# Three layers on one core: the output copies of the sparse attention on one engine, its rope on GpSimd, and a later place for two small steps

## The chip, the cores and the metric

The kernel runs on one core of a Trainium2 chip. The metric is the device time of one execution in microseconds (us), smaller is better; three executions were timed.

## What is computed

Two layers of a transformer and one of differential attention over 256 tokens of width 1024, all in float32. Layer 1 (`ab_layer`) mixes a top-k attention and a forget-gate attention, layer 2 (`c_layer`) is a sparse attention with three branches, each followed by an MLP with squared ReLU; layer 3 is `diff_attention_layer`. The change lies in the attention of layer 2. With 256 tokens its window of 512 covers all keys, and all four blocks of 64 keys are selected, so that two of its branches are plain causal attentions over two sets of keys:

```python
def nsa_mixer(q, k_cmp, v_cmp, k_sel, v_sel, k_win, v_win, gate_logit, ...):
    ...
    gates = jax.nn.sigmoid(gate_logit.astype(jnp.float32)).reshape(b, s, g, C_HPG, N_BRANCH)
    ...
        s_s = jnp.einsum('bqghd,bgqkd->bghqk', qb, k_g) * scale
        p_s = masked_softmax(s_s, valid_s[:, :, None]).astype(v_g.dtype)
        o_s = jnp.einsum('bghqk,bgqkd->bqghd', p_s, v_g)
        ...
        s_w = jnp.einsum('bqghd,bkgd->bghqk', qb, kw) * scale
        p_w = masked_softmax(s_w, valid_w).astype(vw.dtype)
        o_w = jnp.einsum('bghqk,bkgd->bqghd', p_w, vw)
        out = gb[..., 0:1] * o_c + gb[..., 1:2] * o_s + gb[..., 2:3] * o_w

def c_layer(u, w_in, b_gate, pe_k, pe_v, wk1, wk2, wv1, wv2, w_out, cos, sin):
    ...
    q = partial_rope(q.reshape(b, s, C_HEADS, HEAD_DIM), cos, sin)
    ...
    o = nsa_mixer(q, kc, kv(vc), ks, kv(vs), kw, kv(vw), gl + b_gate, pe_k, pe_v, wk1, wk2, wv1, wv2)
    return o @ w_out
```

There are 16 heads in two groups. Branch c attends over compressed keys, and is put together apart from the loop that is told of here.

## The kernel before

Each engine has its own list of instructions, written out by hand; they run in the order of that list and meet through counting semaphores. Weights stream in as 270 units of 128 x 1024, each of which ScalarE rounds (`wh`) and VectorE turns into a remainder (`wl`), a "split"; TensorE then makes three products a tile. That is most of the kernel.

In the middle stands the attention loop of layer 2. Step n is head n (0 to 15), with both plain branches. A step passes through these stages, and `DEEP` = 3 turns lie between its scores and its transposes:

- **scores** (TensorE, L1185) into a bank of `pair` (128 queries by 2 x 128 keys) and one of `acc` (128 by 2 x 256), two of each in rotation;
- **peaks** (VectorE, L2027, four instructions): mask and row maximum, negated, into one of three `probs` buffers;
- **exponentials** (ScalarE, L1501, four), with their sums;
- **reciprocal** of the sums (VectorE, L2406, in `inverted`);
- **weighing** (GpSimd): a small product with the gates (L1944) and two large ones on `probs` (L1923);
- **transpose 0 and 1** (TensorE, L984, three matmuls each) into the bank `ptp`. The first is copied out by ScalarE (`p_first`, L1489), the second by VectorE (`p_second`, L2057). The second transpose waits for the first one's copy, the next step's first for the second one's;
- **mix** (TensorE, L1198, eight matmuls) into the one bank `misc`;
- **copy of `misc`** (`c_kept(n)`, L1709 on ScalarE, L2411 on VectorE) into `o_tok` or `Y`. It raises `s_scaled`.

The mix of step n waits until all copies up to n-1 are counted in `s_scaled`. In turn `it` of the loop, TensorE does transpose 0 of step it-3, scores of step it, transpose 1 of step it-3 and the mix of step it-4. From turn 16 the mix comes ahead of transpose 1. VectorE's turn is: in even turns the copy of step it-5; the reciprocal of step it-2; `p_second` of step it-3; peaks of step it; and extras (a split in three turns, query remainders L2305, the compressed branch). ScalarE's turn is: in odd turns the copy of step it-5; `p_first` of step it-3; exponentials of step it-1; extras. The last two copies stand behind the loop.

TensorE has more in some turns: turn 3, 4, 7 and 8 the scores of the compressed branch (L1206, L1211), turns 3 and 5 four transposes of queries (L420), turn 14 four of the compressed probabilities (L1249), turns 16 and 17 part of the outputs' transposition (L1259, L1263).

The second half of the queries (eight heads) gets its rotary embedding (rope) on VectorE in turn 2 (L531 to L534), and is needed by the query transposes of turns 3 and 5. A rope is four products into a temporary, a difference and a sum.

Of the kernel before, what the change touches and what calls it, by code (L numbers as in the profile page):

```python
# [9 lines left out]
ACT = mybir.ActivationFunctionType  # L10
# [4 lines left out]
SEQ = 256  # L15
# [46 lines left out]
GW = 512  # L62
# [25 lines left out]
G_AB, G_QI, G_QA, G_KV, G_QB, G_KB, G_VB, G_ABO, G_C, G_CO, G_L = 0, 1, 2, 3, 5, 6, 7, 8, 10, 14, 16  # L88


def left(g):

    return g - min(max(g - G_ABO, 0), 2) - min(max(g - G_CO, 0), 2)
# [10 lines left out]
DEEP = 3  # L104
# [102 lines left out]
def program(nc, x, stream, consts_d, cols_d, rows_d, sel_d, out):  # L207
    with ExitStack() as ctx:  # L208
# [15 lines left out]
        Y = sb("Y", [P, T, AB_IN])  # L224
# [38 lines left out]
        misc = ctx.enter_context(nc.psum_tensor("misc", [P, 512], F32))  # L263
# [11 lines left out]
        ev_act, ev_dve = sem("ev_act"), sem("ev_dve")  # L275
# [16 lines left out]
        s_turned, s_copied, s_mixed = sem("s_turned"), sem("s_copied"), sem("s_mixed")  # L292
        s_coef, s_scaled, s_weighed = sem("s_coef"), sem("s_scaled"), sem("s_weighed")
        cmp_scored, parts_added = sem("cmp_scored"), sem("parts_added")
        q_roped, dve_mid = sem("q_roped"), sem("dve_mid")
# [41 lines left out]
        def heads_of(ap, n):  # L337
            return ap.rearrange("p t (h d) -> p t h d", h=n)
# [185 lines left out]
        def rope(eng, chain, ap, heads, tmp, done=None):  # L524

            x1, x2 = ap[:, :, :, 0:HALF], ap[:, :, :, HALF:ROPE]
            c, s = rope_tab(C_COS, heads), rope_tab(C_SIN, heads)
            n = T * heads * HALF
            tv = [tmp[:, k * n:(k + 1) * n].rearrange("p (t h d) -> p t h d", t=T, h=heads)
                  for k in range(4)]  # L530
            chain.link(*[eng.tensor_tensor(tv[k], a, b, ALU.mult)  # L531
                         for k, (a, b) in enumerate(((x1, c), (x2, s), (x2, c), (x1, s)))])
            both = [eng.tensor_tensor(x1, tv[0], tv[1], ALU.subtract),
                    eng.tensor_tensor(x2, tv[2], tv[3], ALU.add)]  # L534
            if done is None:
                chain.link(*both)
            else:
                for ins in both:
                    ins.then_inc(done, 1)
# [54 lines left out]
        vaf = va[:, :, :].rearrange("p t d -> p (t d)")  # L594
# [86 lines left out]
        STEPS_AB = A_HEADS // 2 + B_HEADS // 2  # L681
        FOX = B_HEADS // 2
        STEPS_C = C_HEADS
# [46 lines left out]
        def c_out(n):  # L730


            if n < HPG:
                return o_tok[:, n // 4, n % 4 * SEQ:(n % 4 + 1) * SEQ]
            c0 = C_IN + n % 4 * SEQ
            return Y[:, (n - HPG) // 4, c0:c0 + SEQ]
# [734 lines left out]
        def _(act):  # L1471
# [231 lines left out]
                for rows in own(g):  # L1703
                    s_.activation(c_keys(g, 0)[rows, :, :], src, ACT.Copy).then_inc(q_hi, 1)

            def c_kept(n):

                act.wait_ge(s_mixed, STEPS_AB + n + 1)
                s_.activation(c_out(n), misc[:, 0:SEQ], ACT.Copy).then_inc(s_scaled, 1)  # L1709

            for it in range(1, STEPS_C + DEEP):
                if it >= DEEP + 2 and it % 2 == 1:
                    c_kept(it - DEEP - 2)
                if 0 <= it - DEEP < STEPS_C:
                    p_first(STEPS_AB + it - DEEP)
                if it - 1 < STEPS_C:
                    exponentials(STEPS_AB + it - 1)
                if it in CO_HIGH:
                    split(U_CO + CO_HIGH.index(it))
                if it in (STEPS_C, STEPS_C + 1):  # L1720
                    act_turn_block(act, 4, ccs=(it - STEPS_C,))
                if it == 1:
                    evac(act, G_C + 3, U_CQ2 + 4, 0, Y[:, 0, CQ + GW:CQ + 2 * GW], rr(N_A1), GW)
                if it in (4, 6):
                    q_high(it // 2, Z_C + it // 2 + 1)
                if it == 11:
                    act.wait_ge(dve_mid, 3)
                    s_.activation(pc[:, :], pc[:, :], ACT.Exp).then_inc(act_prep, 1)
            act.sem_inc(z_act, 2)
            c_kept(STEPS_C - 2)  # L1730
            output_and_turn(U_CO, 5, G_MLP1)
            mlp(FT, U_M1, N_M1, 6, G_L0)

# [139 lines left out]
        def _(pool):  # L1873
# [65 lines left out]
            g.memset(gvr, 0.0).then_inc(pool_const, 1)  # L1939
            pool.wait_ge(dve_prep, 6)  # L1940
            for it in range(STEPS_C):
                s_ = STEPS_AB + it
                pool.wait_ge(s_coef, s_ + 1)
                pc_.link(g.tensor_tensor(c_stat(cf, s_), c_stat(rs, s_),  # L1944
                                         gate_t[:, :, 1:3, it].rearrange("p t b -> p b t"), ALU.mult))
                weighed(s_, cf)
# [50 lines left out]
        def _(dve):  # L1997
# [69 lines left out]
            def output_and_turn(g, u0, b, gain, last_scaled):  # L2067
                split(u0 + LEAD)
                last_scaled()
                for uu in (1, 2):  # L2070
                    split(u0 + uu + LEAD)
                    dve_turn_block(dve, b - 1, ccs=(uu + 1,))
                split(u0 + 3 + LEAD)
                residual_group(g, u0, 4, 0, ahead=False)
                for uu in range(4, 8):
                    split(u0 + uu + LEAD)
                    if uu in (5, 6):
                        dve_turn_block(dve, b, gain, (uu - 5,), KD)
                residual_group(g + 1, u0 + 4, 4, 1, ahead=False)
                dve_turn_block(dve, b, gain, (2, 3), KD)  # L2080
# [322 lines left out]
            def inverted(st):  # L2403

                dve.wait_ge(s_exped, 2 * st + 2)
                v_.reciprocal(c_stat(rs, st), c_stat(su, st)).then_inc(s_coef, 1)  # L2406

            def c_kept(n):

                dve.wait_ge(s_mixed, STEPS_AB + n + 1)  # L2410
                v_.tensor_copy(c_out(n), misc[:, 0:SEQ]).then_inc(s_scaled, 1)  # L2411

            for it in range(STEPS_C + DEEP):
                if it == 1:
                    inverted(STEPS_AB)
                    evac(dve, G_C + 3, U_CQ2 + 4, 1, Y[:, 1, CQ + GW:CQ + 2 * GW], rr(N_A1), GW)
                if it >= DEEP + 2 and it % 2 == 0:
                    c_kept(it - DEEP - 2)
                if 1 <= it - 2 < STEPS_C:
                    inverted(STEPS_AB + it - 2)  # L2420
                if 0 <= it - DEEP < STEPS_C:
                    p_second(STEPS_AB + it - DEEP)
                if it < STEPS_C:
                    peaks(STEPS_AB + it)
                if it == 2:
                    dve.wait_ge(ev_act, left(G_CO))
                    dve.wait_ge(ev_dve, left(G_CO))
                    rope(v_, ch, heads_of(Y[:, :, CQ + GW:CQ + 2 * GW], 8), 8, tmp, q_roped)
                if it in CO_LOW:
                    split(U_CO + CO_LOW.index(it))  # L2430
                if it in (STEPS_C, STEPS_C + 1):
                    dve_turn_block(dve, 4, ccs=(it - STEPS_C,))
                if it in (4, 6):
                    q_low(it // 2, Z_C + it // 2 + 1, 4 + it)
                if it in (5, 9):
                    b = it // 9
                    dve.wait_ge(cmp_scored, b + 1)
                    parts = acc[2 + b][:, :].rearrange("p (t h a n) -> p t h n a", t=T, h=HPG, a=2)
                    for t in range(T):
                        v_.tensor_reduce(pc5[:, t, b], parts[:, t], AX.X, ALU.add).then_inc(parts_added, 1)  # L2440
                if it == 10:
                    dve.wait_ge(parts_added, 2 * T)
                    ch.link(v_.tensor_reduce(cmx, pcall, AX.X, ALU.max))
                    ch.link(v_.tensor_scalar(cmx, cmx, FLOOR, None, ALU.max))
                    v_.tensor_tensor(pcall, pcall, over_keys, ALU.subtract).then_inc(dve_mid, 1)
                if it == 12:
                    dve.wait_ge(act_prep, 5)
                    ch.link(v_.tensor_reduce(cmx, pcall, AX.X, ALU.add))
                    ch.link(v_.tensor_scalar(cmx, cmx, 1e-30, None, ALU.max))
                if it == 13:  # L2450
                    ch.link(v_.reciprocal(cmx, cmx))
                    ch.link(v_.tensor_tensor(cm3, cm3, gate_t[:, :, 0, :], ALU.mult))
                    v_.tensor_tensor(pcall, pcall, over_keys, ALU.mult).then_inc(dve_prep, 1)
                if it == 15:
                    dve.wait_ge(pe_prep, 5)
                    v_.tensor_copy(pct[:, :], acc[3][:, :]).then_inc(dve_prep, 1)
            dve.wait_ge(dve_prep, 12)
            dve.sem_inc(z_dve, 3)
            output_and_turn(G_CO, U_CO, 5, G_MLP1, lambda: c_kept(STEPS_C - 1))
            mlp(FT, U_M1, 6, G_L0)  # L2460

# [268 lines left out]
```

## Time and profile before

| | |
|---|---|
| median of three runs | 916.49 us (915.96 to 917.15) |
| the profiled execution | 915.96 us, span of its instructions 913.9 us |
| TensorE, matmuls | 886.0 us busy, 97% |
| VectorE | 645.7 us, 71% |
| ScalarE | 512.4 us, 56% |
| GpSimd | 120.4 us, 13% |
| granted TensorE clock | full in all 40 slices |

The profile page gives busy time, the span in 40 slices, and the chain that ended last. The slices of TensorE read 9 tenths or more from the second to the sixteenth and from the twentieth on, and 8, 7 and 7 between 366 and 434 us: that is the loop above. The rest of the reading is by the timeline there: each line is one or several like instructions, with start and duration, and the idle time of the engine ahead of it.

### The profile page before, as it was taken

To read this page: it belongs to the slowest core of one execution; us is meant where nothing else is said; L and a number is where in the kernel's file an instruction comes from. 1 tells how busy PE (TensorE), PEld (TensorE's weight loads), DVE (VectorE), ACT (ScalarE), POOL (GpSimd) and SP (SyncE) were. 2 spreads that over 40 slices of the span, in tenths; PEclk is the share of its full clock that TensorE was granted. 3 is DMA by queue.
4 is the path that set the end of the run, shared out by engine and by line. 5 is a ranking of instruction groups with operands and counts; after the bars stand their busy time and mean duration, and the time that the engine had idled before them with its cause. 6 is when DMAs were issued, how large, how long until landed. Compare 5 with 4: busy or idle time off the path is not lost. (4 is left out here: it accounts for less than half of the span.)

```text
span 913.9 us, 14730 instructions
## 1 busy us (share of the span) xinstructions
PE 886.0 (97%) x4732; PEld 726.5 (79%) x4732; DVE 645.7 (71%) x1319; ACT 512.4 (56%) x1025; POOL 120.4 (13%) x162
## 2 busy tenths in 40 slices
PE   8999999999999999877999999999999999999998
PEld 7878787888888888654778888888887778878876
DVE  4768856766666689776467666666887778777785
ACT  6654845445444475685354454444656766666573
POOL 1310300000000000354010000000430401400401
PEclk9999999999999999999999999999999999999999
DMA  9642143666555647001336556656464445454431
GB/s 344 222 161 93 52 152 122 208 197 192 191 198 187 198 163 238 24 28 44 108 123 207 189 198 192 193 193 191 156 207 160 131 146 166 157 176 149 161 116 47
DMA packets 41608, 145.77 MB, mean 160 GB/s; under 512 B 4688, under 2 KB 6224, under 8 KB 41552
## 3 DMA queue, kind: packets, MB, share of 16 engines
q1 hardware_dynamic: 41264, 144.96, 47.6%
q8 instruction: 34, 0.56, 0.2%
q14 instruction: 22, 0.18, 0.1%
q10 hardware_dynamic: 288, 0.07, 0.0%
HBM read 143.97 MB, written 1.05 MB: 159 GB/s over the span
## 5 line engine op out<-in xcount | busy, mean ns | idle before, releaser
L466 DVE TENSOR_TENSOR wl<-raw,wh 128x1024 fp32r<-128x1024 f32 (+2 forms) x270 | 329.7, 1224 | 90.8 <-ACT wh L461 88.3
L461 ACT ACTIVATE wh<-raw 128x1024 fp32r<-128x1024 f32 (+2 forms) x270 | 281.6, 1046 | 65.5 <-PE acc L358 43.4
L356 PE MATMUL acc<-wh,xhl 128*128 128x512 f32 (+1 forms) x472 | 190.8, 404 | 1.3 <-DVE wl L466 0.9
L358 PE MATMUL acc<-wh,xhl 128*128 128x512 f32 (+1 forms) x472 | 184.4, 391 | 0.0
L357 PE MATMUL acc<-wl,xhl 128*128 128x512 f32 (+1 forms) x472 | 183.9, 390 | 0.0
L356 PEld LDWEIGHTS acc<-wh,xhl 128*128 128x128 f32 x472 | 88.7, 188 | 25.9 <-issue 8.0
L358 PEld LDWEIGHTS acc<-wh,xhl 128*128 128x128 f32 x472 | 88.6, 188 | 19.2
L357 PEld LDWEIGHTS acc<-wl,xhl 128*128 128x128 f32 x472 | 88.8, 188 | 16.3
L356 PE MATMUL acc<-wh,hh 128*128 128x512 f32 x256 | 100.2, 391 | 0.0
L357 PE MATMUL acc<-wl,hh 128*128 128x512 f32 x256 | 100.0, 391 | 0.0
L358 PE MATMUL acc<-wh,hl 128*128 128x512 f32 x256 | 99.6, 389 | 0.0
L1527 ACT ACTIVATE hh<-hq 128x256 fp32r<-128x256 f32 x64 | 26.7, 418 | 77.2 <-PE acc L358 72.4
L822 PE MATMUL ptp<-xhl,wh 128*128 128x512 f32 x256 | 64.1, 390 | 1.1 <-DVE hr L2089 1.1
L822 PE MATMUL misc<-xhl,wh 128*128 128x512 f32 x256 | 64.3, 391 | 0.7 <-DVE hr L2089 0.7
L1521 ACT ACTIVATE probs<-ptp 128x256 f32<-128x256 f32 x32 | 12.3, 384 | 93.7 <-PE ptp L829 93.7
L2089 DVE TENSOR_TENSOR hr<-ptp,probs 128x256 f32<-128x256 f32 x32 | 13.6, 424 | 67.5 <-ACT probs L1521 67.5
L510 POOL TENSOR_SCALAR st<-st 128x2 f32<-128x2 f32 x7 | 2.4, 338 | 441.9 <-ACT o_tok L503 269.2
L822 PEld LDWEIGHTS ptp<-xhl,wh 128*128 128x128 f32 x256 | 47.8, 188 | 11.2 <-issue 1.4
L822 PEld LDWEIGHTS misc<-xhl,wh 128*128 128x128 f32 x256 | 47.7, 188 | 11.2 <-DVE wl L466 1.5
L358 PEld LDWEIGHTS acc<-wh,hl 128*128 128x128 f32 x256 | 48.1, 188 | 10.2
L356 PEld LDWEIGHTS acc<-wh,hh 128*128 128x128 f32 x256 | 48.2, 188 | 9.3
L357 PEld LDWEIGHTS acc<-wl,hh 128*128 128x128 f32 x256 | 48.2, 188 | 8.7
(307 smaller groups left out, 1321.9 us busy)
## 6 DMA issues: line engine op xcount, KB each, us to landing
raw<-stream SPq DMA_DIRECT2D x266, 512.0 KB, 3.4
raw<-stream SPq DMA_DIRECT2D x4, 352.0 KB, 5.7
h<-x SPq DMA_DIRECT2D x4, 256.0 KB, 3.9
out<-h SPq DMA_DIRECT2D x3, 256.0 KB, 2.1
row<-rows SPq DMA_DIRECT2D x1, 700.0 KB, 8.9
cst<-consts SPq DMA_DIRECT2D x1, 539.0 KB, 7.0
probs<-sel SPq DMA_DIRECT2D x1, 512.0 KB, 7.8
out<-h SPq DMA_DIRECT2D x2, 128.0 KB, 2.1
```

What stands on the lines that cost most here:

```text
L356: nc.tensor.matmul(out_, ah, bh, start=start, stop=False, skip_group_check=True)
L357: nc.tensor.matmul(out_, ah, bl, start=False, stop=False, skip_group_check=True)
L358: return nc.tensor.matmul(out_, al, bh, start=False, stop=stop_, skip_group_check=True)
L461: nc.scalar.activation(used(u, wh[:, u % SPLIT, :]), used(u, raw[:, u % RAW, :]), ACT.Copy).then_inc(w_hi, 1)
L466: nc.vector.tensor_tensor(used(u, wl[:, u % SPLIT, :]), used(u, raw[:, u % RAW, :]), used(u, wh[:, u % SPLIT, :]).bitcast(F32), ALU.subtra ...
L510: chain_link(nc.gpsimd.tensor_scalar(dst, src, 1.0 / width, EPS, ALU.mult, ALU.add))
L822: nc.tensor.matmul((ptp, misc)[f % 2][:, :], wh[:, u % SPLIT, k * P:(k + 1) * P], xhl[:, KD + k, :, :].rearrange("p a s -> p (a s)"), star ...
L1521: s_.activation(probs[:, f % 2, 0:SEQ], (ptp, misc)[f % 2][:, SEQ:2 * SEQ], ACT.Copy).then_inc(z_cross, 1)
L1527: s_.activation(hh[:, f % 2, :], hq[:, f % 2, :], ACT.Copy).then_inc(hid_hi, 1)
L2089: v_.tensor_tensor(hr[:, f % 2, :], bank[:, 0:SEQ], probs[:, f % 2, 0:SEQ], ALU.add).then_inc(z_summed, 1)
```

## The change

Four things change, in the loop of layer 2 alone.

- ScalarE has no copies of `misc` any more. VectorE does all sixteen. In turns 5 to 15 each stands behind the peaks of the turn, in turns 16 to 18 ahead of `p_second`.
- The rope of the second half of the queries goes from VectorE's turn 2 to GpSimd, between the weighing of step 0 and that of step 1.
- The exponentials of step 1 go from ScalarE's turn 2 to its turn 3, behind `p_first` of step 0.
- The reciprocal of step 0 goes from the head of VectorE's turn 1 to the head of its turn 2, behind the peaks of step 1.

The list of TensorE is the same.

```diff
@@ ScalarE
-            def c_kept(n):
-
-                act.wait_ge(s_mixed, STEPS_AB + n + 1)
-                s_.activation(c_out(n), misc[:, 0:SEQ], ACT.Copy).then_inc(s_scaled, 1)
-
             for it in range(1, STEPS_C + DEEP):
-                if it >= DEEP + 2 and it % 2 == 1:
-                    c_kept(it - DEEP - 2)
                 if 0 <= it - DEEP < STEPS_C:
                     p_first(STEPS_AB + it - DEEP)
-                if it - 1 < STEPS_C:
+                if it == 3:
+                    exponentials(STEPS_AB + 1)
+                if it != 2 and it - 1 < STEPS_C:
                     exponentials(STEPS_AB + it - 1)
...
             act.sem_inc(z_act, 2)
-            c_kept(STEPS_C - 2)
@@ GpSimd
             for it in range(STEPS_C):
+                if it == 1:
+                    pool.wait_ge(ev_act, left(G_CO))
+                    pool.wait_ge(ev_dve, left(G_CO))
+                    rope(g, pc_, heads_of(Y[:, :, CQ + GW:CQ + 2 * GW], 8), 8, vaf[:, 512:1024], q_roped)
@@ VectorE
             for it in range(STEPS_C + DEEP):
                 if it == 1:
-                    inverted(STEPS_AB)
                     evac(dve, G_C + 3, U_CQ2 + 4, 1, Y[:, 1, CQ + GW:CQ + 2 * GW], rr(N_A1), GW)
-                if it >= DEEP + 2 and it % 2 == 0:
+                if 0 <= it - 2 < STEPS_C:
+                    inverted(STEPS_AB + it - 2)
+                if it >= STEPS_C:
                     c_kept(it - DEEP - 2)
-                if 1 <= it - 2 < STEPS_C:
-                    inverted(STEPS_AB + it - 2)
                 if 0 <= it - DEEP < STEPS_C:
                     p_second(STEPS_AB + it - DEEP)
                 if it < STEPS_C:
                     peaks(STEPS_AB + it)
-                if it == 2:
-                    dve.wait_ge(ev_act, left(G_CO))
-                    dve.wait_ge(ev_dve, left(G_CO))
-                    rope(v_, ch, heads_of(Y[:, :, CQ + GW:CQ + 2 * GW], 8), 8, tmp, q_roped)
+                if DEEP + 2 <= it < STEPS_C:
+                    c_kept(it - DEEP - 2)
...
             dve.sem_inc(z_dve, 3)
+            c_kept(STEPS_C - 2)
             output_and_turn(G_CO, U_CO, 5, G_MLP1, lambda: c_kept(STEPS_C - 1))
```

VectorE between turns 5 and 6. Before, the copy of step 1 (`L2411`) stands behind turn 5's sums and ahead of the reciprocal (`L2406`), the second transpose's copy (`L2057`) and the peaks (`L2027`, ISA) of turn 6:

```order
L2440 TENSOR_REDUCE va<-acc 128x128 x2
L2411 COPY o_tok<-misc 128x256
L2406 RECIPROCAL rs<-su 128x4
L2057 COPY pt<-ptp 128x384
L2027 ISA probs,nb<-pair,cst 128x128
L2027 ISA nb 128x1
```

After, between turns 6 and 7 (the lines are two to five lower: the copy is `L2409`, the reciprocal `L2404`), the copy of step 1 follows the last of turn 6's peaks:

```order
L2025 ISA probs,nb<-acc,cst 128x256
L2025 ISA nb 128x1
L2409 COPY o_tok<-misc 128x256
L2303 SCALAR_TENSOR_TENSOR xhl<-acc,xhl 64x2x256 x2
L2404 RECIPROCAL rs<-su 128x4
L2055 COPY pt<-ptp 128x384
```

The copy has moved from the head of turn 6 to behind its peaks.

ScalarE in turns 1 to 3 (`L1501` exponentials, `L520` the last quarter's copy out, `L1489` the first transpose's copy), as one piece of the difference:

```order
 L1501 ACTIVATE probs,su<-probs,nb 128x256 x2
 L520 ACTIVATE Y<-acc,st 128x512
-L1501 ACTIVATE probs,su<-probs,nb 128x128 x2
-L1501 ACTIVATE probs,su<-probs,nb 128x256 x2
-L1489 ACTIVATE pt<-ptp 128x384
+L1489 ACTIVATE pt<-ptp 128x384
+L1501 ACTIVATE probs,su<-probs,nb 128x128 x2
+L1501 ACTIVATE probs,su<-probs,nb 128x256 x2
```

The exponentials of step 1 have moved behind the first copy of `ptp`.

GpSimd at the loop's start, after the change (`L1942` the product with the gates, `L1917` the weighing, `L531` to `L534` the rope):

```order
+L1942 TENSOR_TENSOR cf<-rs,sml 128x4
+L1917 TENSOR_TENSOR probs<-probs,cf 128x256
+L1917 TENSOR_TENSOR probs<-probs,cf 128x512
+L531 TENSOR_TENSOR va<-Y,cst 128x128 x4
+L533 TENSOR_TENSOR Y<-va 128x2x8x8
+L534 TENSOR_TENSOR Y<-va 128x2x8x8
+L1942 TENSOR_TENSOR cf<-rs,sml 128x4
```

The six instructions of the rope have come between step 0 and step 1.

## Rows read from the trace of the kernel before

**Rows 1.** Busy us by engine in one stretch: PE, PEld, DVE, ACT, POOL; clock.

```profile
400.00:410.00 10.00, 6.34 (x44) 4.11 (x45) 8.76 (x37) 7.12 (x25) 5.22 (x8) 1.00 0.17 52
```

**Rows 2.** Waits, 370 to 435 us: who waited for whom, us, times, longest.

```profile
PE ptp L984 <- POOL probs L1923: 8.7, 10, 1.9
...
PE misc L1198 <- DVE Y L2411: 2.5, 3, 1.4
```

**Rows 3.** Timeline, TensorE, turn 13: start, duration, line, out<-in, count, idle before.

```profile
412.21 0.55 PE L984 MATMUL ptp<-cst,probs 128*128 128x128 f32 x3 [0.94 <-POOL probs L1923]
...
413.43 0.52 PE L984 MATMUL ptp<-cst,probs 128*128 128x128 f32 x3
413.88 0.87 PE L1198 MATMUL misc<-pt,Y 128*64 128x256 f32 x8
```

**Rows 4.** Timeline, TensorE, turn 16: a mix that waited, and the next.

```profile
423.84 0.87 PE L1198 MATMUL misc<-pt,Y 128*64 128x256 f32 x8 [0.83 <-DVE Y L2411]
424.64 0.55 PE L984 MATMUL ptp<-cst,probs 128*128 128x128 f32 x3
```

**Rows 5.** Timeline, VectorE, turns 13, 14 and 16.

```profile
413.99 0.56 DVE L2057 COPY pt<-ptp 128x384 f32<-128x384 f32 x1 [0.78 <-PE ptp L984]
...
415.57 0.35 DVE L2451 RECIPROCAL sml<-sml 128x32 f32<-128x32 f32 x1
...
418.75 1.59 DVE L466 TENSOR_TENSOR wl<-raw,wh 128x1024 fp32r<-128x1024 f32 x1
...
423.28 0.41 DVE L2411 COPY Y<-misc 128x256 f32<-128x256 f32 x1
```

**Rows 6.** Timeline, TensorE, transpose 0 of turns 3, 4, 5 and 16.

```profile
375.19 0.55 PE L984 MATMUL ptp<-cst,probs 128*128 128x128 f32 x3 [0.27 <-POOL probs L1923]
...
379.98 0.55 PE L984 MATMUL ptp<-cst,probs 128*128 128x128 f32 x3 [1.40 <-POOL probs L1923]
...
383.37 0.55 PE L984 MATMUL ptp<-cst,probs 128*128 128x128 f32 x3
...
422.46 0.55 PE L984 MATMUL ptp<-cst,probs 128*128 128x128 f32 x3 [0.61 <-POOL probs L1923]
```

**Rows 7.** Timeline, TensorE, compressed scores of turn 7, both transposes of turn 8.

```profile
393.21 0.39 PE L1206 MATMUL acc<-unseen,idr 128*128 128x256 f32 x1
...
394.24 0.55 PE L984 MATMUL ptp<-cst,probs 128*128 128x128 f32 x3
...
396.14 0.54 PE L984 MATMUL ptp<-cst,probs 128*128 128x128 f32 x3
```

**Rows 8.** Timeline: VectorE and GpSimd, turns 2 and 3; ScalarE, turn 13.

```profile
375.34 0.28 DVE L2027 CUSTOM_DVE_ANT_0 probs<-pair,cst 128x128 f32<-128x128 f32 x1
...
377.78 0.17 DVE L2406 RECIPROCAL rs<-su 128x4 f32<-128x4 f32 x1
...
378.32 1.61 POOL L1923 TENSOR_TENSOR probs<-probs,cf 128x256 f32<-128x256 f32 x2
...
412.80 0.49 ACT L1489 ACTIVATE pt<-ptp 128x384 f32<-128x384 f32 x1 [0.97 <-PE ptp L984]
...
414.94 1.04 ACT L461 ACTIVATE wh<-raw 128x1024 fp32r<-128x1024 f32 x1
```

**Rows 9.** Ropes on GpSimd in layer 1: durations (ns min/median/max), timeline of the slower.

```profile
L531 POOL TENSOR_TENSOR hq<-Y,cst x12: 218/460/1517, 23.7 to 46.3; 128x128 f32<-128x128 f32 x8, 128x16 f32<-128x16 f32 x4
...
44.61 3.24 POOL L531 TENSOR_TENSOR hq<-Y,cst 128x128 f32<-128x128 f32 x4 [6.52 <-ACT Y L520]
...
48.34 0.46 POOL L534 TENSOR_TENSOR Y<-hq 128x128 f32<-128x128 f32 x1
```

**Rows 10.** Timeline, turn 17: ScalarE's copy, TensorE's mix, VectorE's reciprocal.

```profile
427.96 0.38 ACT L1709 ACTIVATE Y<-misc 128x256 f32<-128x256 f32 x1
...
428.48 0.87 PE L1198 MATMUL misc<-pt,Y 128*64 128x256 f32 x8 [0.58 <-ACT Y L1709]
...
428.70 0.17 DVE L2406 RECIPROCAL rs<-su 128x4 f32<-128x4 f32 x1
```

## The prediction, made before the change was run

> **What bounds the kernel now.** First the busy shares: TensorE is busy 97% of the span, so time is won or lost where it waits. Then the span in 40 slices: TensorE's two lowest, 388 to 434 us, lie in the sparse attention loop (375 to 435 us). Then the busy time of stretches: one 10 us stretch of the loop has TensorE busy 6.34 us, VectorE 8.76, ScalarE 7.12 and GpSimd 5.22, with the granted clock at 1.00 [rows 1]. No engine is full, so this loop is a chain of latencies. The view of waits, cut to that stretch, says which: TensorE waits 8.7 us for the weighed probabilities of GpSimd, and only 2.5 us, in three waits, for the copy that frees `misc` [rows 2]. What follows the loop is 100% TensorE, so a microsecond added in the loop is one added to the kernel.
>
> One turn `it` of the loop on TensorE is: transpose 0 of step it-3, scores of step it, transpose 1 of step it-3, mix of step it-4. The turn at 412.21 has transpose 1 at +1.22 and the mix at +1.67 [rows 3]. I call the start of transpose 0 in turn `it` T(it) and walk from it.
>
> **The change, part by part.**
>
> *The copies.* A copy of `misc` (`c_kept(n)`) must precede the mix of step n+1, since that overwrites the same bank: mix(it-4) waits for copy(it-5). Before, the copy is at the head of turn `it` on ScalarE or VectorE, ready when the mix comes. After, in turns 5 to 15, it stands on VectorE behind the second transpose's copy and the peaks of the same turn. These two wait for transpose 1 and for the scores of the same turn on TensorE. So the turn becomes one serial chain, with nothing beside it:
> - T to the VectorE copy of transpose 1: 413.99 against T = 412.21, 1.78 us [rows 3, 5];
> - that copy and four peaks: 413.99 to 415.57, 1.58 us [rows 5];
> - copy of `misc`, start to the mix that waited for it: 423.28 to 423.84, 0.56 us [rows 4, 5];
> - mix to the next matmul: 423.84 to 424.64, 0.80 us [rows 4].
>
> The sum is 4.72 us a turn. Before, the eleven turns from T(5) = 383.37 to T(16) = 422.46 took 39.09 us [rows 6], 3.55 each. TensorE work that stands in some turns used to fill waits and now adds to the chain: turn 5 has four more transposes (three take 413.43 to 413.88, so four some 0.60), turn 14 as many, turn 7 has compressed scores from 393.21 to 394.24, 1.03 [rows 7], and turn 8 has eight more small matmuls between scores and transpose 1, which there starts at 396.14 against T(8) = 394.24, 1.90 instead of 1.22, so +0.68 [rows 7]. After: 11 x 4.72 + 0.60 + 0.60 + 1.03 + 0.68 = 54.83 us. Against 39.09 that is **+15.7 us**.
>
> Is another wait longer than 4.72? VectorE's extras stand behind the copy; the longest single one is a weight split of 1.59 [rows 5]. VectorE is then free at T + 3.36 + 0.33 + 1.59 = T + 5.3, and its next copy is due at T + 4.72 + 1.78 = T + 6.5. The reciprocal at T + 5.3 reaches transpose 0 of two turns later in 2.20 us [rows 8], T + 7.5, due at T + 9.4. ScalarE takes 2.14 us for a copy and four exponentials (412.80 to 414.94) [rows 8]. All covered, and if a cover were short by 1 us in each of two turns that would be 2 us. The eight copies taken off ScalarE and the reciprocal that no longer stands behind a copy earn nothing, since neither is late now.
>
> *The start of the loop.* The reciprocal of step 0 moves behind the peaks of step 1, to their end, 375.34 [rows 8]. From a reciprocal to the transpose that it releases, through GpSimd, takes 377.78 to 379.98, 2.20 us [rows 6, 8]. So T(3) = 377.54, against 375.19 [rows 6]: +2.35. The exponentials of step 1 now stand behind the ScalarE copy of transpose 0, which starts 0.59 after T (412.80 against 412.21 [rows 3, 8]): they end at 377.54 + 0.59 + 2.14 = 380.27, and T(4) = 382.47 against 379.98, +2.49. GpSimd does the rope in between. It weighs step 0 from 375.9 for 1.61 us [rows 8] and is free at 377.5. Its rope of eight heads is not in this place before, but two of the same shape are in the first layer: six instructions at the median of 0.460 us give 2.76, and the slower of the two took 44.61 to 48.80, 4.19 [rows 9]. By the first, GpSimd is free at 380.3, just when step 1 is due; by the second at 381.7, and T(4) is 1.2 later. I take the first: VectorE works on a weight split beside the slow one (the row of 1.517 us is the longest), and between 377.5 and 380.3 it waits. Bounds 0 and +1.2. The rope off VectorE earns nothing: VectorE then waits there anyway. The Trainium skill, GPSIMD Engine Reference, section Key points, says that GpSimd shares its SBUF interfaces with VectorE and contends with VectorE instructions of two SBUF inputs; by that rule too the split slows a rope and this place does not. From T(4) to T(5) TensorE has no wait (3.39 us [rows 6]), so **+2.5 us** goes into the loop.
>
> *The end.* Copy 11, in turn 16, is back at the head of VectorE's turn: it starts when mix(11) ends, at about T(16) + 0.1, mix(12) follows 0.56 later and transpose 1 at T + 1.45, where it was 424.64 - 422.46 = 2.18 [rows 4, 6]: -0.7. Copy 12 ran on ScalarE at 427.96 and let mix(13) go at 428.48; now it waits on VectorE for the turned block and the reciprocal of 428.70, and starts at 428.8 [rows 10]: +0.85. Copy 13 stays, and copy 14, in the outer projection's shade, has over 2 us to spare. Together **+0.1**. The TensorE list is the same as before, no DMA is added, and the three weight splits of the loop stay behind the same turns.
>
> **Sum:** 15.7 + 2.5 + 0.1 = 18.3 us. The profiled execution took 915.96 (span 913.9), the median of three is 916.49. 915.96 + 18.3 = 934.3, and against the median 934.8, which I predict.
>
> **The rivals.**
>
> *The clock falls.* In a turn of 4.72 us TensorE would issue for 1.22 + 0.45 + 0.80 = 2.47 us and be idle 2.25 us in one piece. The thinnest stretch before was 6.34 of 10 us busy, at 1.00 [rows 1], and I have no row at 1.2 GHz. At half the clock each turn grows by up to 2.47, 11 turns by 27 us: 962; with half of them slow 948. For it: the new turn is thinner than any stretch seen. Against: clock 1.00 in every slice. Chance 0.08. The Trainium skill, TensorE: Matmul & The Clock Gate, section A second HAM failure mode: psum-queue depth-cycling, tells of a clock that swings where TensorE goes idle for short times between groups of matmuls often enough; by that rule 948 to 962, and the thin stretch of 6.34 us does not bear it out.
>
> *Partly covered.* The chain is there, but some turns find their copy earlier (peaks that overlap more closely, shorter hand-overs after an idle TensorE). With a turn of 4.2 instead of 4.72 the loop loses 5.7 less: 929, down to 921. Against it: all four terms come from waits that ended last. Chance 0.07.
>
> *Faster.* If copy(it-5) were ready when transpose 1 ends, T + 1.67, the change would only shorten the chain that bounds now: the copy no longer stands ahead of the reciprocal in turns 6, 8, 10, 12 and 14 (0.33 each, 1.7 in all), the rope leaves VectorE (1.3). That is -3, to 913.5. It decides from the point where the copy starts before T + 1.1; by the rows it can't before T + 3.36. For it: only that the waits for GpSimd are the largest now [rows 2]. Chance 0.03.
>
> *Only the start.* If the mix did not need the copy of the step just before but an older one, the loop would keep its pace: 916.5 + 2.5 = 919. Against it: one bank, `misc`, for all mixes, and the wait counts every copy. Chance 0.02.
>
> **How the numbers follow.** Forecast 0.80: 934.8, own range 931 to 940 (down: one more hand-over hidden, the start free; up: rope +1.2, 0.1 us more in each turn +1.1, a cover short by 2). Clock 0.08, partly covered 0.07, faster 0.03, only the start 0.02. The range 930 to 940 holds the forecast and a little of the covered case. Within 0.2%, which is about what a measurement of this kernel can tell from no change, I put 0.02, faster 0.03, slower 0.95.
>
> **What would show it.** In the changed profile TensorE's wait at the mix for the VectorE copy of `misc` should stand first in the loop's waits, eleven times some 2.2 us, 24 us in all, and that for GpSimd's probabilities shrink to the first two turns. Turns 9 to 13 should be 4.7 us apart, and the reciprocal of step 0 should come at 375.3. The copy's row should start 3.4 us after transpose 0. GpSimd's rope should run from 377.5 to about 380.3. The forecast is wrong if the mix starts less than 1 us after transpose 1, if the clock in the loop is under 1.00, or if the time from mix(13) to the end of the span is not what it was, 913.9 - 428.5 = 485.4 us.

## The result and the profile after

The changed kernel takes 950.52 us (947.0 to 953.92, four runs) against 916.48 us: ratio 1.037, 95% interval 1.0331 to 1.0411. The prediction was 934.8 with a range of 930 to 940. The sign was right, the size was not: the loss is 34 us, not 18. The profiled execution took 952.18 us, its span is 950.3.

The page of the changed kernel shows one thing that the forecast did not have: the granted clock (tenths, 40 slices of 23.8 us) is down between 380 and 475 us. T(n) is again the start of transpose 0 in turn n.

```profile
PE   8999999999999998776799999999999999999998
...
PEclk9999999999999999765899999999999999999999
```

Busy time of stretches, answering to [rows 1] (TensorE, its weight loads, VectorE, ScalarE, GpSimd; clock; DMA share; GB/s):

```profile
400.00:410.00 10.00, 7.82 (x40) 6.70 (x40) 2.08 (x11) 5.38 (x19) 3.29 (x5) 0.67 0.00 0
410.00:420.00 10.00, 5.63 (x26) 3.77 (x27) 5.88 (x25) 3.18 (x10) 1.82 (x3) 0.50 0.16 52
420.00:430.00 10.00, 7.10 (x36) 5.14 (x32) 4.31 (x17) 4.84 (x19) 3.63 (x6) 0.71 0.00 0
...
440.00:450.00 10.00, 5.63 (x25) 3.72 (x24) 5.42 (x25) 4.83 (x18) 1.82 (x3) 0.50 0.00 0
...
460.00:470.00 10.00, 7.49 (x50) 3.75 (x46) 3.08 (x7) 3.72 (x11) 1.82 (x3) 1.00 0.00 0
```

A clock of 0.50 is the level of 1.2 GHz for the whole stretch, 1.00 that of 2.4; between them a stretch holds both. The waits of 370 to 460 us, against [rows 2]:

```profile
PE misc L1198 <- DVE o_tok L2409: 17.5, 8, 2.2
PE misc L1198 <- DVE Y L2409: 6.5, 3, 2.2
...
PE ptp L984 <- POOL probs L1917: 2.7, 1, 2.7
```

The wait at the mix for VectorE's copy stands first, eleven times 2.18, 24.0 us in all, and that for GpSimd has shrunk from 8.7 to 2.7. That is the forecast chain. One turn of it, turn 14, in the timelines of TensorE and VectorE, against [rows 3] and [rows 5]:

```profile
444.95 0.90 PE L984 MATMUL ptp<-cst,probs 128*128 128x128 f32 x3
...
446.94 0.84 PE L984 MATMUL ptp<-cst,probs 128*128 128x128 f32 x3
...
449.96 1.55 PE L1198 MATMUL misc<-pt,Y 128*64 128x256 f32 x8 [2.18 <-DVE Y L2409]
451.44 1.12 PE L1249 MATMUL acc<-cst,va 128*128 128x128 f32 x4
...
447.81 0.56 DVE L2055 COPY pt<-ptp 128x384 f32<-128x384 f32 x1 [3.19 <-PE ptp L984]
...
449.39 0.42 DVE L2409 COPY Y<-misc 128x256 f32<-128x256 f32 x1
449.73 1.22 DVE L466 TENSOR_TENSOR wl<-raw,wh 128x1024 fp32r<-128x1024 f32 x1
```

VectorE's part is the 1.58 us of the forecast (447.81 to 449.39), and the hand-over to the mix 0.57. TensorE's parts are not: from transpose 0 to VectorE's copy 2.86 us instead of 1.78, from the mix to the next matmul 1.48 instead of 0.80. The turn, without its extra transposes, takes 6.49 us instead of 4.72. The mix of eight matmuls reads 1.55, where it was 0.87 at full clock.

The start of the loop, against [rows 6, 8, 9] (GpSimd's weighing and rope, ScalarE's first copy, transpose 0 of turns 3 and 4, VectorE's reciprocal of step 0):

```profile
376.62 1.61 POOL L1917 TENSOR_TENSOR probs<-probs,cf 128x256 f32<-128x256 f32 x2
378.19 1.70 POOL L531 TENSOR_TENSOR va<-Y,cst 128x128 f32<-128x128 f32 x4
...
380.37 0.46 POOL L534 TENSOR_TENSOR Y<-va 128x128 f32<-128x128 f32 x1
...
379.23 0.49 ACT L1489 ACTIVATE pt<-ptp 128x384 f32<-128x384 f32 x1 [4.29 <-PE ptp L984]
...
378.29 0.90 PE L984 MATMUL ptp<-cst,probs 128*128 128x128 f32 x3 [2.68 <-POOL probs L1917]
...
383.77 0.87 PE L984 MATMUL ptp<-cst,probs 128*128 128x128 f32 x3
...
376.02 0.17 DVE L2404 RECIPROCAL rs<-su 128x4 f32<-128x4 f32 x1
```

This execution lies 0.7 us behind that of the kernel before even ahead of the loop: its first ten matmuls, zeros at the start of the program, take 4.64 us where they took 3.92. e7, which changes nothing there, has the same 4.64, so this is no effect of the change. Less that, transpose 0 of turn 3 comes at 377.6, where 377.54 was forecast, and the rope runs undisturbed, 2.64 us. But the three transposes after the idle 2.68 us read 0.90 us where they read 0.55 before: there the clock is down for the first time in the loop.

### The profile page after: what moved, and what is told of

The parts are those of the page before. It is cut to its first block and busy times, and to the rows that moved or that the text cites. A ratio compares the mean times of both kernels' runs of the same rounds, so it can differ in the third digit from the quotient of the medians.

```text
span 950.3 us, 14730 instructions
## 1 busy us (share of the span) xinstructions
PE 905.6 (95%) x4732; PEld 743.8 (78%) x4732; DVE 646.4 (68%) x1321; ACT 509.9 (54%) x1017; POOL 122.9 (13%) x168
```

## The experiments

The question was what the 16 us over the forecast are. My theory after the result: the serial turn is as forecast, and the idle time that it makes on TensorE lets the clock fall, which lengthens TensorE's parts of the same chain. Rivals: the changed start lets the clock down and the turns only keep it there; the rope or the load of sixteen copies on VectorE does it; or the chain itself is longer.

**e1: copies at the head.** The changed kernel with VectorE's copies of turns 5 to 15 ahead of `p_second`; rope, start and the engine of the copies stay as changed:

```diff
-                if it >= STEPS_C:
+                if it >= DEEP + 2:
                     c_kept(it - DEEP - 2)
...
-                if DEEP + 2 <= it < STEPS_C:
-                    c_kept(it - DEEP - 2)
```

> The changed kernel with one thing undone: the copies of misc of turns 5 to 15 stand ahead of p_second again (all on VectorE). Theory (the copy's place behind the peaks makes each turn serial, and the idle time so made lets the clock fall): the wait at the mix goes, turns are 3.5 us apart again, and what stays is the later start, 2.5 us, perhaps 1 us more if its idle stretch of 2.7 us lowers the clock for some turns: 919 to 921 us, clock 1.00 from turn 6 on. Rival (rope on GpSimd, or the load of sixteen copies on VectorE, or the start's low clock, makes the loop slow): 930 us or more.

Measured: 920.66 us, ratio 1.0048 (1.0034 to 1.0062). One edit takes back 30 of the 34 us. The stretches of the profiled execution show one dip, after the start, and then the full clock:

```profile
380.00:390.00 10.00, 8.72 (x47) 6.41 (x46) 5.66 (x25) 7.28 (x29) 4.75 (x10) 0.66 0.00 1
390.00:400.00 10.00, 8.61 (x65) 6.26 (x66) 8.26 (x37) 7.98 (x27) 6.21 (x11) 1.00 0.01 2
```

So the rope and VectorE's load fall as causes of those 30 us, and so does the thought that a clock once let down stays down.

**e2: the late copies alone**, on the kernel before:

```diff
@@ ScalarE
-                if it >= DEEP + 2 and it % 2 == 1:
-                    c_kept(it - DEEP - 2)
...
-            c_kept(STEPS_C - 2)
@@ VectorE
-                if it >= DEEP + 2 and it % 2 == 0:
-                    c_kept(it - DEEP - 2)
...
+                if it >= STEPS_C:
+                    c_kept(it - DEEP - 2)
                 if 0 <= it - DEEP < STEPS_C:
                     p_second(STEPS_AB + it - DEEP)
                 if it < STEPS_C:
                     peaks(STEPS_AB + it)
...
+                if DEEP + 2 <= it < STEPS_C:
+                    c_kept(it - DEEP - 2)
...
+            c_kept(STEPS_C - 2)
```

> The kernel before with one thing done: all copies on VectorE, in turns 5 to 15 behind the peaks. Rope, reciprocal of step 0 and exponentials of step 1 stay where they were. Theory: serial turns and a low clock without the changed start: 946 to 949 us, eleven waits of 2.18 us at the mix, mean clock in the loop 0.6 to 0.75. Rival (the clock was let down by the idle stretch at the start, and the turns only kept it there): clock 1.00 and 932 us. Second rival (the start does all): 916 to 920.

Measured: 948.75 us, 1.0361 (1.0342 to 1.0379). With the start as before the clock is full up to 390 us, through the loop's first turns, and falls only when the waits at the mix have begun (the first mix that waits, at 388.11, and the stretches):

```profile
388.11 0.87 PE L1198 MATMUL misc<-pt,Y 128*64 128x256 f32 x8 [2.19 <-DVE o_tok L2403]
```

```profile
380.00:390.00 10.00, 7.01 (x54) 5.31 (x55) 6.38 (x28) 5.62 (x21) 5.47 (x10) 1.00 0.00 0
390.00:400.00 10.00, 5.63 (x33) 3.83 (x31) 5.64 (x24) 6.42 (x21) 3.03 (x6) 0.83 0.01 2
400.00:410.00 10.00, 7.82 (x40) 6.64 (x35) 3.22 (x12) 2.24 (x9) 1.33 (x3) 0.50 0.00 0
```

Hence the turns themselves let the clock down; the start is not needed for it.

**e3: the idle time filled.** The changed kernel with matmuls of zeros in TensorE's list, where it would wait. `keep_clock(bank, n)` is n matmuls of zeros, 128x512, into a bank that is free; the two added waits see to that:

```diff
+                if it == 3:
+                    keep_clock(ptp, 10)
                 if 0 <= it - DEEP < STEPS_C:
                     turn_p(STEPS_AB + it - DEEP, 0)
...
+                if it == 5:
+                    pe.wait_ge(q_lo, 10)
+                    keep_clock(acc[3], 7)
+                if it == 6:
+                    pe.wait_ge(parts_added, 2)
+                if 6 <= it < STEPS_C:
+                    keep_clock(acc[2], 8)
                 if DEEP < it < STEPS_C:
                     c_mix(it - DEEP - 1)
```

> The changed kernel with TensorE kept at work while it waits: matmuls of zeros, ten ahead of transpose 0 of turn 3, seven ahead of the mix of turn 5, eight ahead of each mix of turns 6 to 15 (about 1.8 us of the 2.18 at full clock), into banks that are free. Theory: the clock stays at 1.00, the waits at the mix stay in place behind the zeros, and what is left is the serial chain by itself: 934 to 936 us. Rival (the slow records are no loss of time, or the chain is longer than 4.72 us by itself): 948 us or more.

Measured: 934.62 us (934.29 to 938.07), 1.0206 (1.0185 to 1.0227). More work on TensorE, 16 us less time. Turn 11 in its timeline, zeros and all:

```profile
417.21 0.55 PE L984 MATMUL ptp<-cst,probs 128*128 128x128 f32 x3
...
418.43 0.52 PE L984 MATMUL ptp<-cst,probs 128*128 128x128 f32 x3
418.71 2.07 PE L795 MATMUL acc<-zero 128*128 128x512 f32 x8
421.13 0.87 PE L1198 MATMUL misc<-pt,Y 128*64 128x256 f32 x8 [0.35 <-DVE o_tok L2418]
421.94 0.55 PE L984 MATMUL ptp<-cst,probs 128*128 128x128 f32 x3
```

The zeros end 0.35 us before the mix may go, so they hold nothing up. The turn is 421.94 - 417.21 = 4.73 us, and the clock 1.00 in every stretch of the profiled execution (three of the four executions have a mean clock of 1.000, the fourth, 938.07 us, has 0.995). This is the chain by itself: 934.62 measured, 934.8 predicted. What is left between it and the changed kernel, 950.52 - 934.62 = 15.9 us, is the price of the clock.

**e12: the copies between.** The changed kernel with the copies of turns 5 to 15 behind `p_second` but ahead of the peaks:

```diff
+                if DEEP + 2 <= it < STEPS_C:
+                    c_kept(it - DEEP - 2)
                 if it < STEPS_C:
                     peaks(STEPS_AB + it)
-                if DEEP + 2 <= it < STEPS_C:
-                    c_kept(it - DEEP - 2)
```

> The changed kernel with the copies of turns 5 to 15 one place further up: behind p_second, ahead of the peaks. Theory of the serial turn: the copy starts 1.11 us earlier in a turn (1.58 less 0.47), the mix waits 1.1 instead of 2.18 us, turns take 3.6 us by the chain, close to the 3.5 that the path through GpSimd sets, and TensorE's idle pieces halve, so the clock stays at 1.00 after the start: 921 to 925 us. Rival (any wait at the mix lets the clock fall): 930 us or more. Second rival (the chain is no matter of the copy's place): 950 us.

Measured: 924.73 us, 1.0103 (1.008 to 1.0127). The mix waits 1.07 us, and a turn takes 419.16 - 415.54 = 3.62:

```profile
415.54 0.55 PE L984 MATMUL ptp<-cst,probs 128*128 128x128 f32 x3
...
418.36 0.87 PE L1198 MATMUL misc<-pt,Y 128*64 128x256 f32 x8 [1.07 <-DVE o_tok L2409]
419.16 0.55 PE L984 MATMUL ptp<-cst,probs 128*128 128x128 f32 x3
```

TensorE is busy 6.79 of 10 us in its thinnest stretches, and their clock is 1.00. That is the profiled execution; one of the four took 929.5 us at a mean clock of 0.989, where the others have 0.996, and which stretch was slow in it no profile shows. The copy's place by 1.1 us decides 26 us: a turn shorter by 1.1 us eleven times, and the clock.

**e6: the start alone**, on the kernel before:

```diff
                 if it == 1:
-                    inverted(STEPS_AB)
                     evac(dve, G_C + 3, U_CQ2 + 4, 1, Y[:, 1, CQ + GW:CQ + 2 * GW], rr(N_A1), GW)
...
-                if 1 <= it - 2 < STEPS_C:
+                if 0 <= it - 2 < STEPS_C:
                     inverted(STEPS_AB + it - 2)
@@ ScalarE
-                if it - 1 < STEPS_C:
+                if it == 3:
+                    exponentials(STEPS_AB + 1)
+                if it != 2 and it - 1 < STEPS_C:
                     exponentials(STEPS_AB + it - 1)
```

> The kernel before with the changed start alone: reciprocal of step 0 behind the peaks of step 1, exponentials of step 1 behind the first copy of ptp. Rope, copies and their engines as before. Theory (the start costs 2.5 us of waiting and 1 to 1.5 us by the clock that falls in its idle stretch): 919.5 to 921 us, clock below 1.00 only between 380 and 390 us. Rival (in e1 the later copies on VectorE or the rope cost the 4 us): 917 us or less.

Measured: 920.37 us, 1.004 (1.0026 to 1.0054). The clock is down for a short time and 1.00 before and after:

```profile
375.00:380.00 5.00, 2.32 (x13) 1.88 (x12) 4.57 (x24) 0.76 (x4) 1.81 (x3) 0.85 0.01 2
380.00:385.00 5.00, 5.00 (x22) 4.44 (x23) 1.93 (x11) 3.53 (x17) 1.87 (x4) 0.50 0.00 2
385.00:390.00 5.00, 4.95 (x38) 3.57 (x39) 3.67 (x13) 4.95 (x20) 2.20 (x5) 0.97 0.00 0
```

The start costs 3.5 us, some 0.9 of them by the clock (T(5) against that of e8 below, which has the same start at full clock, each counted from the first scores).

**e7: the rope alone** on GpSimd, on the kernel before; the edit is that of the change.

> The kernel before with the rope of the second half of the queries on GpSimd, between the weighing of steps 0 and 1, and nothing else. Theory: six instructions of 0.41 to 0.46 us (2.6 us) end at about 377.8, as the reciprocal of step 1 is ready, so transpose 0 of turn 4 neither gains nor loses more than 0.3 us: 916 to 917 us. Rival (the rope delays the weighing of step 1 since VectorE works beside it): 918 us or more. Second rival (VectorE's 1.3 us were on the path): 915.5 or less.

Measured: 916.42 us, 0.9996 (0.9987 to 1.0005). No change, as forecast: the rope's last instruction ends at 378.04, and GpSimd's work for step 1 starts there at once.

**e8: e1 with the start filled:**

```diff
+                if it == 3:
+                    keep_clock(ptp, 10)
                 if 0 <= it - DEEP < STEPS_C:
                     turn_p(STEPS_AB + it - DEEP, 0)
```

> The kernel of e1 (the changed start, rope on GpSimd, all copies on VectorE at the head of its turn) with ten matmuls of zeros ahead of transpose 0 of turn 3, which waits 2.68 us there. Theory: the clock stays at 1.00 and what the low clock cost after the start comes back, 1.4 us of the 3.9 that e1 is over the kernel before: 919 to 919.5 us. Rival (the zeros delay the transpose, or the clock was no loss): 920.5 us or more.

Measured: 920.31 us, 1.0043 (1.0029 to 1.0056). That missed: 0.35 us under e1, where 1.4 was expected. Two things are in it. First, only two of the five executions have a mean clock of 1.000, and they took 919.73 and 919.85 us; the other three have 0.996 and took 920.31 to 921.14. Where their clock fell no profile shows. Second, the profiled execution, at full clock, has a span 0.9 us under that of e1 (917.9 against 918.8). From the first scores of the loop to T(5) it gains 1.6 us, as expected (386.75 - 370.63 = 16.1, against 388.14 - 370.45 = 17.7), but from T(5) to T(16) it takes 38.9 us against 38.4, and it started 0.2 us later; why the loop of e1 runs 0.5 us faster was not looked into.

The end of the loop is alike in both. From transpose 0 of turn 16 to the end of the span e1 takes 918.8 - 426.57 = 492.2 us and e8 the same, where the kernel before takes 913.9 - 422.46 = 491.4: copy 12, on VectorE behind the turned block, costs its 0.85, and nothing is gained at the mix before it, as no copy was late there. In e3, which has the late copies, that stretch is 932.8 - 441.27 = 491.5 us: +0.1, the forecast.

**e4 and e5: a faster loop?** The thought was that the loop of the kernel before is bound by peaks, extras, reciprocal, GpSimd, transpose 0. e4 puts each reciprocal ahead of the extras; e5 does so from turn 2 on and leaves that of step 0 where it was (the diff is that of e5):

```diff
-                if 1 <= it - 2 < STEPS_C:
-                    inverted(STEPS_AB + it - 2)
                 if 0 <= it - DEEP < STEPS_C:
                     p_second(STEPS_AB + it - DEEP)
                 if it < STEPS_C:
                     peaks(STEPS_AB + it)
+                if 2 <= it <= STEPS_C:
+                    inverted(STEPS_AB + it - 1)
```

> The kernel before with the reciprocal of step it-1 right behind the peaks of turn it, ahead of VectorE's extras, instead of behind them at the head of the next turn. Theory (the loop of the kernel before is bound by the path peaks, extras, reciprocal, GpSimd, transpose 0): the extras leave the path, waits for GpSimd shrink from 8.7 us to some 4: 911 to 914 us. Rival (the exponentials end later than the extras, so the reciprocal waits there and holds the extras back): 916 us within 0.3%.

> The kernel before with the reciprocal of step it-1 right behind the peaks of turn it, as in e4, but only from turn 2 on: that of step 0 keeps its old place at the head of turn 1. In e4 it had gone behind the peaks of step 1, transpose 0 of turn 3 waited 2.68 us and the clock fell to 0.83 in the next 10 us. Theory (e4's gain in the loop was eaten by that start): 2.4 us of start and about 0.5 to 1 us of low clock come back: 913 to 915 us, clock 1.00. Rival (early reciprocals gain nothing in themselves): 916 us or more.

Measured: e4 917.59 us, 1.0015 (1.0005 to 1.0025), e5 915.66 us, 0.999 (0.9981 to 0.9999). e4 was expected at 911 to 914 us. It had repeated the start of the change by moving the reciprocal of step 0, and paid for it with the wait of 2.68 us and a clock of 0.83 in the next 10 us. e5 gains, but less than the 2 to 4 us expected: from T(5) to T(16) it takes 421.59 - 383.49 = 38.1 us against 39.1. VectorE is busy 9.0 of 10 us in two stretches there, and one of its extras, beside which GpSimd now weighs, has grown:

```profile
405.51 1.47 DVE L2445 TENSOR_TENSOR va<-va,sml 128x512 f32<-128x512 f32 x1
```

In the kernel before the same instruction takes 0.69 us, with GpSimd idle. That these are what eats the rest of the gain was not tried.

**e9 and e10** are e5 with the rope on GpSimd as in the change, and e5 with three more copies on ScalarE:

```diff
@@ ScalarE
-                if it >= DEEP + 2 and it % 2 == 1:
+                if it >= DEEP + 2 and (it % 2 == 1 or it in (10, 12, 14)):
                     c_kept(it - DEEP - 2)
@@ VectorE
-                if it >= DEEP + 2 and it % 2 == 0:
+                if it >= DEEP + 2 and it % 2 == 0 and it not in (10, 12, 14):
                     c_kept(it - DEEP - 2)
```

> e5 (reciprocals ahead of the extras from turn 2 on) and the rope on GpSimd. Theory: the rope and the early reciprocals meet nothing of each other, but the early reciprocal of step 1 no longer stands ahead of VectorE's rope, so T(4) comes 0.3 us earlier as in e7: 915.3 us, no more than 0.5 under e5. Rival (the rope on GpSimd holds the weighing of step 1, which in e5 is ready earlier): 916 us or more.

> e5 and the copies of turns 10, 12 and 14 on ScalarE, in which VectorE has its longest extras (in e5 it is busy 18 of 20 us between 400 and 420). Theory: VectorE's copy of the second transpose, late there, comes up to 0.4 us earlier in three turns: 914.5 to 915.3 us. Rival (ScalarE, busy 7.9 of 10 us there, becomes late with the first transpose's copy): 915.7 us or more.

Measured: e9 915.47 us, 0.9987 (0.9978 to 0.9996), e10 915.24 us, 0.9985 (0.9976 to 0.9994). e5, e9 and e10 lie just under the kernel before, 1.0 to 1.3 us, and are not told apart from each other. They are the fastest versions here. By the profiles e10 takes 37.6 us from T(5) to T(16), 0.5 less than e5, but in its profiled execution the clock reads 0.69 in 380 to 385 us, after a wait of 1.61 us that e5 has as well (1.62) without a dip.

## Why the prediction was wrong

**The step that failed** is the one that took the granted clock for 1.00 in turns of 4.72 us. It stood among the rivals ("the clock falls", 948 to 962, chance 0.08), and that rival came true, at 950.5. The evidence given against it, that every slice of before shows the full clock, was about a loop in which TensorE is busy 6.3 of 10 us or more, and about one execution: of 21 executions of the kernel before that were taken beside e7, seven have a mean clock of 1.000 and fourteen one of 0.997 to 0.999, and e7's own 0.998 is a single dip. The forecast turn, with 2.47 us of issue in 4.72, lay outside what the trace had shown, and said so; then "no row at 1.2 GHz" should have meant an open question of perhaps one in two, and a range up to 962. The rule cited from the Trainium skill, TensorE: Matmul & The Clock Gate, section A second HAM failure mode: psum-queue depth-cycling, that a clock swings when TensorE goes idle for short times between groups of matmuls, agrees with e2: with eleven idle pieces of 2.18 us the clock of its stretches reads 1.00, 0.83, 0.50 and then between 0.50 and 0.83 up to 460 us.

**Its price** was also off: doubling TensorE's 2.47 us gave up to 27 us in eleven turns. At half the clock a turn takes 6.49 us, 1.77 more, not 2.47, as TensorE's parts grew without doubling: from transpose 0 to transpose 1 1.22 became 1.99, from there to VectorE's copy 0.56 became 0.87, and from the mix to the next matmul 0.80 became 1.48. And the clock was not low all the time. From T(5) to T(16) the changed kernel takes 458.05 - 387.48 = 70.6 us and e3 441.27 - 386.70 = 54.6: 16.0 us for the clock. With 0.8 before T(5) and 0.7 behind T(16) that is 17.5, the difference of the spans (950.3 and 932.8).

**The serial turn** held in each term. VectorE's rows of e3 in turn 11:

```profile
418.99 0.56 DVE L2064 COPY pt<-ptp 128x384 f32<-128x384 f32 x1 [1.10 <-PE ptp L984]
...
420.57 0.42 DVE L2418 COPY o_tok<-misc 128x256 f32<-128x256 f32 x1
```

T to VectorE's copy 418.99 - 417.21 = 1.78, to the copy of `misc` 420.57 - 418.99 = 1.58, to the mix 0.56, to the next matmul 0.81. Eleven turns with their extras: 54.83 forecast, 54.57 measured. Waits at the mix: 24 us forecast, 24.0 found.

**The start** was sized right as to waiting (e3 and the kernel before differ by 3.33 us at T(5), 0.65 of them from ahead of the loop, so 2.7 against 2.5), and missed the clock, which is down after its idle 2.68 us: 0.8 us in the changed kernel, some 0.9 in e6.

**The rope** held: undisturbed on GpSimd, 2.64 us where 2.76 was taken, and no effect (e7). **The end** held: +0.1 in e3 (without the late copies it is +0.8, in e1 and e8). **Faster** and **only the start** fell with e2, **partly covered** with e3.

The range left the time out since it took in the unknown lengths of the chain, some us, and cut off the one case with a price of tens.

## What to carry to other kernels

Where several engines pass work round a loop, follow a whole turn before an instruction is moved: if what it frees is needed in the same turn, its place in its own engine's list can make the turn serial, though its engine has time to spare. Where TensorE then idles in each turn, price the turn at the lower clock too, and give that case the weight that the traces leave open; a cure to try is cheap work in the wait (here zeros, 16 us back), a better one to remove the wait (e1, 30 us back). One profiled execution at full clock does not show that a loop is safe from the low one: look at the mean clock of the others too. In a first turn, where nothing fills the pipeline yet, a small step moved behind another costs its full delay.

## What the runs showed of the hardware

- With idle pieces of 2.18 us, one in each turn of 4.9 to 8.1 us, the granted clock went to between 0.50 and 0.83 in stretches of 10 us (e2); with pieces of 1.07 us in turns of 3.6 to 4.7 us it stayed at 1.00 in the profiled execution (e12). One idle piece of 2.68 us at the start was followed by 0.50 for 5 us (e6).
- With matmuls of zeros in the idle pieces the clock stayed at 1.00 (e3, three of four executions; e8, two of five).
- How much of an execution ran at the low clock differs from one to the next, and the time with it: the changed kernel took 947.0 us at a mean clock of 0.978 and 953.9 at 0.967, e3 934.3 at 1.000 and 938.1 at 0.995, e12 924.4 at 0.996 and 929.5 at 0.989.
- The rope alone (e7) had a dip too, 0.83 in 400 to 410 us, after a wait of 1.68 us that the kernel before has as well (1.69 at 401.64) without a dip in its profiled execution; e10 and e5 differ in the same way after 1.6 us. What decides there was not tried, so a wait of this length is no safe one.
- A VectorE product of 128 x 512 from two tiles in SBUF took 1.47 us with GpSimd at work beside it (e5), 0.69 without (the kernel before); a second one 1.02 against 0.69.
